# Attention maps beside memory products: tiles prepared later, memory products ahead of the first scores, the heads' norm in three operations, output turned bank by bank

**Profiler page.** How to read it: one execution, slowest core, us unless ns; L and a number is a source line. 1 busy time by engine, 2 the same in 40 slices (tenths; PEclk the granted TensorE clock), 3 DMA queues, 4 the chain that set the end, 5 groups by cost and what they waited for, 6 DMA issues and landing times.

```text
span 2263.5 us, 32092 instructions
## 1 busy us (share of the span) xinstructions
PE 2028.2 (90%) x12627; PEld 1501.3 (66%) x12627; DVE 886.8 (39%) x1853; ACT 716.0 (32%) x1183; POOL 81.4 (4%) x100
## 2 busy tenths in 40 slices
PE   8999988888899899888888759999999998899998
PEld 8885534443488775444444359778989897788896
DVE  5951111011164641111111166564544475645443
ACT  5321110010144411100001145544545455545553
POOL 3900000000000000000000000000000000000000
PEclk9999999999999999999989879999999999999999
DMA  8059999999973169999999735232455552234552
GB/s 295 31 224 375 423 422 422 422 422 422 422 252 113 63 245 421 422 422 422 422 422 422 312 113 187 75 120 94 151 195 168 158 178 94 90 116 147 188 181 99
DMA packets 147043, 575.44 MB, mean 254 GB/s; under 512 B 12626, under 2 KB 24860, under 8 KB 97788
## 3 DMA queue, kind: packets, MB, share of 16 engines
q1 hardware_dynamic: 144732, 566.75, 65.2%
q0 software_dynamic: 2208, 7.28, 1.1%
HBM read 572.93 MB, written 1.05 MB: 254 GB/s over the span
## 4 chain that ended last, share of the span: by engine, by line
PE 58%; DMA 21%; DVE 8%; SPq 6%; ACT 3%; issue 3%; DVEq 0%; ACTq 0%; POOL 0%; PEldq 0%
PE PS L659 55%; DMA raw_more<-in_expert_w_up_dram 10%; DMA raw<-in_expert_w_up_dram 9%; SPq L523 4%; DVE gb L1641 2%; DVE w_lo L1522 1%; PE PS L774 1%; ACT w_hi L1167 1%; SPq L486 1%; ACT sc L1173 1%; DVE sc L2090 1%; SPq L468 0%; PE PS L894 0%; DMA raw<-in_cross_wkv_dram 0%; ACT PS L1173 0%
## 5 line engine op out<-in xcount | busy, mean ns | idle before, releaser
L1522 DVE TENSOR_TENSOR w_lo<-raw,w_hi 128x1024 fp32r<-128x1024 f32 (+3 forms) x324 | 377.4, 1178 | 296.7 <-ACT w_hi L1167 294.3
L1167 ACT ACTIVATE w_hi<-raw 128x1024 fp32r<-128x1024 f32 (+3 forms) x324 | 325.2, 1017 | 310.4 <-PE PS L659 261.9
L659 PE MATMUL PS<-ah,w_hi 128*128 128x256 f32 x1088 | 309.4, 284 | 4.8 <-issue 3.3
L659 PE MATMUL PS<-ah,w_lo 128*128 128x256 f32 x1088 | 308.6, 284 | 0.0
L659 PE MATMUL PS<-al,w_hi 128*128 128x256 f32 x1088 | 308.5, 284 | 0.0
L659 PEld LDWEIGHTS PS<-ah,w_hi 128*128 128x128 f32 x1088 | 209.5, 193 | 6.3 <-issue 4.3
L659 PEld LDWEIGHTS PS<-al,w_hi 128*128 128x128 f32 x1088 | 209.5, 193 | 0.1
L659 PEld LDWEIGHTS PS<-ah,w_lo 128*128 128x128 f32 x1088 | 209.5, 193 | 0.0
L659 PE MATMUL PS<-raw,xe 128*32 128x512 f32 x1024 | 137.2, 647 | 49.0 <-DMA raw<-in_expert_w_up_dram 47.2
L659 PE MATMUL PS<-raw_more,xe 128*32 128x512 f32 x1024 | 134.4, 634 | 46.2 <-DMA raw_more<-in_expert_w_up_dram 46.2
L1785 DVE COPY back<-PS 128x256 f32<-128x256 f32 x64 | 27.0, 422 | 356.5 <-PE PS L895 356.5
(11 more groups left out here) (344 smaller groups left out, 2900.7 us busy)
## 6 DMA issues: line engine op xcount, KB each, us to landing
raw<-in_expert_w_up_dram SPq DMA_DIRECT2D x128, 1024.0 KB, 25.9
raw_more<-in_expert_w_up_dram SPq DMA_DIRECT2D x128, 1024.0 KB, 26.2
raw<-in_expert_w_down_dram SPq DMA_DIRECT2D x64, 1024.0 KB, 23.0
raw_more<-in_expert_w_down_dram SPq DMA_DIRECT2D x64, 1024.0 KB, 23.1
raw<-in_mlp_w_dram SPq DMA_DIRECT2D x128, 512.0 KB, 3.8
raw<-in_cross_wkv_dram SPq DMA_DIRECT2D x32, 512.0 KB, 4.8
raw<-in_odd_w_qkv_dram SPq DMA_DIRECT2D x24, 512.0 KB, 8.1
raw<-in_even_w_in_dram SPq DMA_DIRECT2D x20, 512.0 KB, 10.5
```

Source lines behind the costliest of these rows:

```text
L659: return pe.matmul(outp, lhsT, rhs, start=start, stop=stop, skip_group_check=True)
L1167: act.activation(tile_view(w_hi, d % CNV, d), tile_view(raw, slots[n], d), ACT.Copy).then_inc(hi_ready, 1)
L1522: dve.tensor_tensor(tile_view(w_lo, d % CNV, d), tile_view(raw, slots[n], d), tile_view(w_hi, d % CNV, d), ALU.subtract).then_inc(lo_ready, 1)
```

**Starting point.**

| quantity | value |
|---|---|
| time, median of 3 runs | 2266.19 us (2266.15 to 2272.34) |
| profiled execution: its time / its span | 2265.26 us / 2263.5 us |
| TensorE busy, share of the span | 90% |
| VectorE / ScalarE busy | 39% / 32% |
| attention steps, layer 0: first scores to first output turn | 1412.5 to 1502.7 us |
| attention steps, layer 1: first scores to first output turn | 1876.6 to 1963.9 us |
| granted TensorE clock, mean of the execution | 0.954 |

**Computes.**

```python
o_a = mla_causal_attention(q_a, k_a, kvh[..., MLA_NOPE:])                 # 6 heads: 6 maps
p = probs(q1, k1) - lam * probs(q2, k2)                                    # 6 heads: 12 maps
o_b = rmsnorm(einsum('bhqk,bhkd->bhqd', p, dv), sub_norm) * (1.0 - lam_init)
o_c = moba_causal_attention(mq, mk, mv, pos, slopes[DIFF_HEADS:])          # 4 heads: 4 maps
o = concatenate([o_a, o_b, o_c], axis=-1) @ w_out
...
kv = rmsnorm(mem, mem_norm) @ cross_wkv      # keys and values of the memory, 1024 x 2048
```

**Modification.**

`KV_PIECES` gets an entry -1 with two pieces, which TensorE multiplies between the turn of the key heads and the first scores; steps 1 and 2 keep one piece each instead of two. TensorE waits for the copied query heads just before it turns the key heads, no longer right after the query turn. ScalarE rounds the next tile one step after a tile is used up, and VectorE subtracts two steps after; the two last tiles are subtracted after the end of the steps. In the two steps that follow the end of a group of eight pieces, TensorE runs six multiplications of constants between the scores and the values. The norm of the six heads is one multiplication by the reciprocal roots and two operations with the weight and the constant, in place of twelve operations and one. The output is turned in four pieces, each with its own wait, and `rows_ready` is signalled in three places (bank 0, banks 1 and 2, bank 3).

```diff
@@ -380,9 +380,8 @@
         GROUP_ENDS = (MLA_H, MLA_H + DIFF_H, MLA_H + 2 * DIFF_H, N_MAPS)
         CHUNKS = (0, 4, 6, 10, 12, 16, 18, N_MAPS)
         N_CHUNKS = len(CHUNKS) - 1
-        KV_PIECES = {**{step: 2 for step in (0, 1, 2)}, **{step: 1 for step in (3, 4, *range(6, 14), *range(15, 23))}}
-        KV_TILE_ENDS = [step for step in range(N_MAPS + 1) if step in KV_PIECES
-                        and sum(KV_PIECES.get(s, 0) for s in range(step + 1)) % 2 == 0]
+        KV_PIECES = {-1: 2, 0: 2, **{step: 1 for step in (1, 2, 3, 4, *range(6, 14), *range(15, 23))}}
+        KV_TILE_ENDS = [step for step in KV_PIECES if sum(KV_PIECES.get(s, 0) for s in range(-1, step + 1)) % 2 == 0]
         KV_GROUP_ENDS = (4, 13)
         HEAD_BANKS = (4, 5, 1)
         MSUM, MSQ_IN, MSQ_OUT, MREC = 200, 202, 208, 214
@@ -1042,15 +1041,14 @@
                 for rows, pieces in ((qrow, range(0, 6)), (krow, range(6, 8))):
                     memory_pieces(0, pieces, b)
                     me.wait(rows_ready)
+                    if rows is krow:
+                        me.wait(heads_copied)
                     for i, bank in enumerate(HEAD_BANKS):
                         for h in (2 * i, 2 * i + 1):
                             for half in range(NH2):
                                 last = pe.transpose(PS[0:MLA_QK, bank, (h % 2) * T + half * P:(h % 2) * T + half * P + P],
                                                     rows[:, half, h * MLA_QK:(h + 1) * MLA_QK], ident[:, :])
                     last.then_inc(turned, 1)
-                    if rows is qrow:
-                        me.wait(heads_copied)
-
 
                 def scores(i):
                     if i >= 2:
@@ -1066,13 +1064,17 @@
                     mm(PS[:, b, T + c0:T + c0 + HD], pT[:, i % 2, P:2 * P], v[:, 0, :], True, False)
                     mm(PS[:, b, T + c0:T + c0 + HD], pT[:, i % 2, 2 * P:BLK], v[:, 1, :], False, True).then_inc(pv_done, 1)
 
+                done = KV_PIECES[-1]
+                memory_pieces(1, range(0, done), 6)
                 me.wait(heads_copied)
-                done = 0
                 for step in range(N_MAPS + 3):
                     if step == 2:
                         pairs_read(0)
                     if step < N_MAPS:
                         scores(step)
+                    if step - 1 in KV_GROUP_ENDS:
+                        for _ in range(6):
+                            mm(PS[:, 2 + step % 2, BLK:BLK + P], ident[:, :], ones[:, :], True, True)
                     if step >= 3:
                         if step - 3 in CHUNKS[2:N_CHUNKS]:
                             me.wait(pv_read)
@@ -1091,10 +1093,8 @@
                         memory_pieces(1 + done // 8, range(done % 8, done % 8 + pieces), 6)
                         done += pieces
                 me.wait(score_read, 2)
+                turn(o2, pieces=4)
                 me.wait(pv_read, 2)
-
-
-                turn(o2)
                 me.g += 1
                 pairs_read(0)
                 me.fresh = KG
@@ -1455,7 +1455,7 @@
                         act.wait_ge(w_used, kv_n + (nb + 1) * KG)
                         dst = ckT[:, 4:6, :].rearrange("p k t -> p (k t)") if nb == 0 else cv[:, 0, 0:TW]
                         f(dst, PS[:, 6, :], ACT.Copy).then_inc(kv_free, 1)
-                    if step in KV_TILE_ENDS:
+                    if step - 1 in KV_TILE_ENDS:
                         me.one_tile()
                 g = me.g
                 me.g += 1
@@ -2104,15 +2104,17 @@
                         dst = ckT[:, 6:8, :].rearrange("p k t -> p (k t)") if nb == 0 else cv[:, 1, 0:TW]
                         tt_copy(dst, PS[:, 7, :]).then_inc(kv_free, 1)
                     if step == N_MAPS:
+                        dve.drain().then_inc(rows_ready, 1)
                         me.wait(root_out)
                         me.link(dve.reciprocal(stat[:, 112:124], stat[:, 124:136]))
+                        heads = "p h (n c) -> p h n c"
+                        normal = stat[:, 112:124].rearrange("p (h n) -> p h n", h=NH2).unsqueeze(3).broadcast_to([P, NH2, DIFF_H, HD])
+                        weight = subn[:, layer, :].unsqueeze(1).broadcast_to([P, DIFF_H, HD])
+                        me.link(tt(o2[:, :, 384:768].rearrange(heads, c=HD), o3[:, :, :].rearrange(heads, c=HD), normal, ALU.mult))
                         for half in range(NH2):
-                            for h in range(DIFF_H):
-                                c = 112 + half * DIFF_H + h
-                                last = stt(out=o2[:, half, 384 + h * HD:384 + (h + 1) * HD], in0=o3[:, half, h * HD:(h + 1) * HD], scalar=stat[:, c:c + 1],
-                                           in1=subn[:, layer, :], op0=ALU.mult, op1=ALU.mult)
-                        me.link(last)
-                        me.link(ts(o2[:, :, 384:768], o2[:, :, 384:768], 1.0 - LAM_INIT[layer], None, ALU.mult))
+                            mine = o2[:, half, 384:768].rearrange("p (n c) -> p n c", c=HD)
+                            last = stt(out=mine, in0=mine, scalar=1.0 - LAM_INIT[layer], in1=weight, op0=ALU.mult, op1=ALU.mult)
+                        last.then_inc(rows_ready, 2)
                     for c in range(N_CHUNKS):
                         if step == min(CHUNKS[c + 1] + 3, N_MAPS):
                             dve.wait_ge(pv_done, pv_seen + CHUNKS[c + 1])
@@ -2124,13 +2126,16 @@
                                 me.link(dve.tensor_reduce(stat[:, 112:124], sq.rearrange("p h (n c) -> p h n c", c=HD), AX, ALU.add))
                                 me.link(ts(stat[:, 112:124], stat[:, 112:124], 1.0 / HD, RMS_EPS, ALU.mult, ALU.add))
                                 dve.drain().then_inc(root_in, 1)
-                    if step in KV_TILE_ENDS:
+                    if step < N_MAPS and step - 2 in KV_TILE_ENDS:
                         me.one_tile()
                 me.wait(prob_turned, 3)
                 me.wait(pv_read)
                 me.g += 1
 
                 dve.drain().then_inc(rows_ready, 1)
+                for end in KV_TILE_ENDS:
+                    if end + 2 >= N_MAPS:
+                        me.one_tile()
                 split_banks(KT, each=True)
                 add_wide(1.0, "rms")
 
```

**Effect.** Run time went down by 0.83%.

The changed kernel takes 2250.03 us in the median of 4 runs (2249.46 to 2252.36); the kernel before took 2269.20 us beside it (2266.15 to 2272.34). The ratio is 0.9917 with a 95% interval of 0.9898 to 0.9936, which on 2269.20 us is 14.5 to 23.1 us less.

The account below looks back on a forecast made before the run. It took TensorE as the bound in most steps, with standstill and slow clock to win: -6.4 us per layer, -12.8 us for both, -1.5 us for layer 0's clock, in all -14 us, to 2252 us, range 2243 to 2261.

Parts of the forecast that it names:

- The two stops at the entry: Entry: TensorE's two stops of 1.65 us, for copied query and key heads, should both go, -3.3 us per layer.
- small stop in the opening steps: Start of the maps: with single pieces in steps 1 and 2, a small stop may remain; no size given.
- The later tiles: Maps: two steps of lag remove VectorE's stop and return about 3.5 of TensorE's 5.7 us of waits.
- The fillers: Maps: twelve filler multiplications per layer cost about 0.2 us each, +2.4 us per layer.
- with the stops gone they are not hidden: Maps: the reason given for counting the fillers' +2.4 us per layer in full, as no standstill remains to cover them.
- The exit: Exit: shorter norm, subtraction of 1.21 us off the path, early turns hidden, two postponed subtractions before the split; about -2 us per layer.
- The clock: Layer 0, steps without a piece: clock fell to 0.69 for ten microseconds; fillers there count for -1.5 us.
- The other way, to 2274 us: Opening and piece-less steps: chain limits, two more clock falls per layer (about 3 us each), fillers add 4.8 us; slower had 0.05.

**Why the prediction was right, and where it was off.**

The prediction was 2252 us with a range of 2243 to 2261 us; the kernel takes 2250.03 us. It forecast 14 us less, and 14.5 to 23.1 us less were measured, about 19 us in the middle. That the absolute time lies closer than the saving is luck: the kernel before had a median of 2266.19 us when the forecast was made and of 2269.20 us beside the result.

**The main cause is that the next weight tile is prepared later: ScalarE rounds it one step after a tile is used up, and VectorE subtracts two steps after.** Before, VectorE stood still for ScalarE's rounding of each tile (20.8 us in one layer's stage) while the scores of the next map became ready, and the delay went on through exponential and copy to TensorE. With this part alone put into the kernel before, the time fell from 2271.63 to 2254.05 us, ratio 0.9936 (0.9915 to 0.9956), TensorE's waits for the turned map fell from 5.7 to 2.0 us per layer, and the stage, from the first turn of the query heads to the first product with `w_out`, fell by 14.0 us in both layers together; the whole change brought 21.1 us there. With this part alone taken out of the changed kernel the stage grew by 5.1 us only. Both numbers hold. The parts overlap in two places: at the exit (4.3 us of the difference), where the late subtraction and the earlier turn take the same time off the path, and in the maps (4.6 us), mostly in TensorE's clock (3.7 us by the estimate from its mean), which in the kernel before was 0.94 in the first layer's maps and stood at 1.00 there with the later tiles alone, though at 0.96 in the second layer of the same execution. Rounding and subtraction were moved together in every run, so their shares stay open.

Point by point:

- *The two stops at the entry, of 1.65 us each, would go: -3.3 us per layer.* Right. With the entry alone put back in the changed kernel both came back at 1.65 us, and the stage took 3.02 us more in each layer; the pieces of memory product fill the time of the copies. The expected small stop in the opening steps came too, 0.59 us.
- *The later tiles would give back 3.5 us per layer of TensorE's waits for the turned map.* Right in mechanism and size. With the later tiles alone in the kernel before the waits fell by 3.7 us (5.7 to 2.0 us in the second layer), and undoing it in the changed kernel lengthened the maps by 3.9 and 3.7 us.
- *The fillers would cost 2.4 us per layer.* This term failed. With the fillers alone left out the maps took 76.9 us instead of 76.7 us: they cost nothing in sum. Their work is 2.8 us per layer, near the forecast, but by luck: the 0.2 us for each came from sixteen turns that ran at a granted clock of 0.58, and at 1.00 the same turns take 1.92 us instead of 3.20 us, while a filler takes two instructions. What failed is the step "with the stops gone they are not hidden". Half of their work is hidden: without them TensorE stands still for 0.64 and 0.54 us in the steps behind the ones without a piece. The other half comes back by the clock, which without them fell once per layer behind the second of these stops (0.79 over 8 us in the first layer, about 1.7 us by an estimate from that window). The prediction had priced the fillers as work and the clock as a separate, smaller item.
- *The exit would give 2 us per layer.* Too much. From the last product with the values to the first with `w_out` it fell from 6.14 and 6.48 us to 5.0 us. The norm shrank by a microsecond (3.00 to 1.99 us, 0.8 us expected) and the turns begin 2.9 us earlier, but the two postponed subtractions of 2.36 us then stand before the split of the output, and TensorE waits 2.41 us. With norm and turn alone put back as before, the stage took 0.33 us more. The prediction named the postponed subtractions, gave them no price of their own, and allowed too little for them.
- *The clock would give 1.5 us in layer 0.* Too little. The first layer's maps were 2.9 us longer than the second's before, and both are 76.7 us at a clock of 1.00 after; from the clocks of 0.94 and 0.98 the estimate is 5.2 and 1.7 us, so the forecast was 5 us short here. It also had the place slightly wrong: the low clock that it read as lying in steps without a piece began 1.6 us behind a stop of 1.35 us in the step behind such a step, and lasted through steps that have pieces.
- What was not foreseen: part is given back behind the stage. In the 15 us behind the wait of 2.41 us the clock is 0.89 in both layers (0.94 and 0.97 before). In the second layer products of 512 columns follow each other every 0.23 us for the first microsecond, then every 0.42 us for three, then every 0.23 us again, which are the two levels of 1.2 and 2.4 GHz. With norm and turn alone as before the clock there was 1.00 and 0.96, and in the first layer the way to the cross attention's first product with its values took 59.0 us instead of 60.6 us; there the clock was low (0.53) during the turns ahead of it, where VectorE's work hides it.
- *The other way, to 2274 us, by the chain of one map and a clock that falls twice more per layer.* It did not come: in the maps of the changed kernel the clock is 1.00 and TensorE waits 1.4 us for the turned map in each layer. The terms that the prediction named for it, four falls of 3 us and 4.8 us of fillers, put 2266 us at 2283 us, so its 2274 us contain some 9 us of gain that it did not name.

The sum came out close in part by luck, because the misses went both ways: the fillers (about 5 us too dear) and the clock in the maps (about 5 us too little won) made the forecast too cautious, the exit and the clock behind it made it too bold. The Trainium skill, "TensorE: Matmul & The Clock Gate", section "What's actually happening", says that the gate has these two states and that TensorE falls to the lower one by idling and rises by being busy; the traces agree in the two levels, and in that each fall looked at, in the maps and behind the exit, follows a standstill. In the maps of the eight traces the clock fell nine times, each time within 2 us behind a stop of 0.54 to 1.65 us. But a stop alone doesn't tell: with rounding and subtraction put back, the maps had stops of up to 1.42 us and a clock of 1.00 in both layers.

Open remains why one stop is followed by a fall and another is not, and so how much of the clock in the maps each part brings. It was 1.00 in both layers of all four traces in which the fillers stand beside at least two other parts, 0.98 with the fillers alone, 0.98 with everything but the fillers, and 1.00 and 0.96 with the later tiles alone. That points to several parts together, each of which removes stops (the entry its 1.65 us, the later tiles and the fillers those behind the steps without a piece), but each is a single execution, and the same instructions gave 1.00 in one layer and 0.96 in the other.

**What to carry to other kernels.**

When two engines prepare something in turn inside a pipelined loop, put the second engine's share a step behind the first's, not directly behind it: in an engine that works in order, a wait for background work holds up the work that the loop needs next. But look at where the last postponed pieces end up; here 2.36 us of them came to stand before the very split that TensorE waited for at the exit. And price filler work together with the standstill that it fills and the clock that it holds: here 2.8 us of it per layer came to nothing in sum.

**What the runs showed of the hardware that was not expected.**

- A stage of 90 us with some 480 products in its maps repeats to 0.01 us between the two layers of one execution (90.07 us in the changed kernel, 93.09 us with the entry as before, 90.40 us with norm and turn as before). That needs more than the same clock: with the tiles prepared in the same step it was 92.72 and 92.50 us, at 1.00 in the maps of both layers. Whole executions of the kernel before ranged from 2262.93 to 2276.16 us.
- The same 472 products with the same stops (0.64, 0.54, 0.25 and 0.58 us) took 77.41 us at a granted clock of 1.00 and 80.61 us at 0.96 within one execution. A stop of 0.54 us was the only one that TensorE made in the 25 us ahead of a fall of the clock.
- Starting the turns earlier made the time behind them slower: a standstill of 2.41 us right before a dense stretch of products went with a clock of 0.89 over its first 15 us, in both layers; without the fillers in both layers too, and with the entry as before and the same exit in one layer of two. Where the same fall came under the turns it cost nothing.
